# Roots of token norms on six columns instead of 768, spread back by products with the identity

## The edit

Sums of squares are formed with the data as the stationary operand and one column of ones as the moving one, so that they come out by token: 128 tokens on the partitions, one column for each block of 128 tokens. Root and reciprocal work on 6 (or 4) columns. A new function, `spread`, multiplies each such column, broadcast over 128 columns, with the identity, which puts the factors back along the columns on all partitions, in PSUM. In the norms ScalarE copies them to SBUF; in the convolution stage VectorE reads them from PSUM, one step later than before. Each use takes one more PSUM buffer, and the loop of the stage has one step more.

```diff
+            def spread(ps, v, n):
+
+                for t in range(n):
+                    last = mm(ps[:, t * P:t * P + P], v[:, t:t + 1].to_broadcast([P, P]), ident, start=True, stop=True)
+                return last
...
 TensorE, norm
-                    for t0, t1 in ((0, LAT), (LAT, TOK))[:1 if ntok == LAT else 2]:
-                        last = mm(ps[:, t0:t1], ones, sq_n[:, k % 2, t0:t1], start=(k == 0), stop=(k == KC - 1))
+                    for t in range(ntok // P):
+                        last = mm(ps[:, t:t + 1], sq_n[:, k % 2, t * P:t * P + P], ones[:, 0:1],
+                                  start=(k == 0 and t == 0), stop=(k == KC - 1 and t == ntok // P - 1))
...
+                pe.wait_ge(*dve_done.at("rs", l, which))
+                spread(take(pe, "rsb", l, which), small[:, 24:32], ntok // P).then_inc(*filled("rsb", l, which))
...
 TensorE, convolution stage
-                for p in range(15):
+                for p in range(16):
...
-                        for t0, t1 in ((0, LAT), (LAT, TOK)):
-                            last = mm(ps[:, t0:t1], ones, csq[:, j % 2, t0:t1], start=True, stop=True)
+                        for t in range(TT):
+                            last = mm(ps[:, t:t + 1], csq[:, j % 2, t * P:t * P + P], ones[:, 0:1], start=True, stop=True)
                         last.then_inc(*filled("css", l, j))
+                    if p >= 4 and c_order[p - 4] < 8:
+
+                        j = c_order[p - 4]
+                        pe.wait_ge(*dve_done.at("crr", l, j))
+                        spread(take(pe, "cbc", l, j), crr[:, j % 2, :], TT).then_inc(*filled("cbc", l, j))
                     if 5 <= p < 9:
-                        turn_values(("ktok", l, p - 5), kT[:, p - 5, :], dve_done.at("l2", l, p - 1), ktok)
+                        turn_values(("ktok", l, p - 5), kT[:, p - 5, :], read("cbc", l, p - 1), ktok)
...
 ScalarE, norm
-                A(rs_n[:, 0:ntok], pair("ss", l, which)[:, 0:ntok], ACT.Sqrt, scale=1.0 / D, bias=eps[:, 0:1])\
-                    .then_inc(*free("ss", l, which))
+                A(small[:, 24:24 + ntok // P], pair("ss", l, which)[:, 0:ntok // P], ACT.Sqrt, scale=1.0 / D,
+                  bias=eps[:, 0:1]).then_inc(*free("ss", l, which))
+                act.wait_ge(*full("rsb", l, which))
+                A(rs_n[:, 0:ntok], pair("rsb", l, which)[:, 0:ntok], ACT.Copy).then_inc(*free("rsb", l, which))
 ScalarE, convolution stage
-                        A(crr[:, j % 2, :], pair("css", l, j)[:, 0:TOK], ACT.Sqrt, bias=eps[:, 0:1])\
+                        A(crr[:, j % 2, :], pair("css", l, j)[:, 0:TT], ACT.Sqrt, bias=eps[:, 0:1])\
                             .then_inc(*free("css", l, j))
 VectorE, norm
-                V.reciprocal(rs_n[:, 0:ntok], rs_n[:, 0:ntok]).then_inc(*dve_done.mark("rs", l, which))
+                V.reciprocal(small[:, 24:24 + ntok // P], small[:, 24:24 + ntok // P]).then_inc(*dve_done.mark("rs", l, which))
 VectorE, convolution stage (crr now has 6 columns)
                         V.reciprocal(crr[:, j % 2, :], crr[:, j % 2, :]).then_inc(*dve_done.mark("crr", l, j))
-                        dve.wait_ge(*dve_done.at("crr", l, j))
+                    if p >= 4 and c_order[p - 4] < 8:
+                        j = c_order[p - 4]
+                        x = (qT, kT)[j // 4][:, j % 4, :]
+                        dve.wait_ge(*full("cbc", l, j))
                         V.scalar_tensor_tensor(out=x, in0=x, scalar=float(P) ** -0.5 if j < 4 else 1.0,
-                                               in1=crr[:, j % 2, :], op0=ALU.mult, op1=ALU.mult)\
-                            .then_inc(*dve_done.mark("l2", l, j))
+                                               in1=pair("cbc", l, j)[:, 0:TOK], op0=ALU.mult, op1=ALU.mult)\
+                            .then_inc(*free("cbc", l, j))
```

More of the change, by code:

```diff
@@ L158, in program @@
         cacc = r(U0 + 2048, 2, TOK + 8)
-        csq, crr = r(U0 + 6144, 2, TOK), r(U0 + 8192, 2, TOK)
+        csq, crr = r(U0 + 6144, 2, TOK), r(U0 + 8192, 2, TT)
         vT4 = r(12288, 4, TOK)
@@ L565, in _ @@
                         last.then_inc(*filled("gc", l))
-                    if p >= 3 and c_order[p - 3] < 8:
+                    if 3 <= p < 15 and c_order[p - 3] < 8:
                         j = c_order[p - 3]
@@ L926, in _ @@
                         if j not in (4, 5):
-                            act.wait_ge(*dve_done.at("l2", l, c_order[c_order.index(j) - 2] if j > 5 or j in (2, 3) else 6 + j))
-                        A(crr[:, j % 2, :], pair("css", l, j)[:, 0:TOK], ACT.Sqrt, bias=eps[:, 0:1])\
+                            act.wait_ge(*full("cbc", l, j - 2 if j > 5 or j in (2, 3) else 6 + j))
+                        A(crr[:, j % 2, :], pair("css", l, j)[:, 0:TT], ACT.Sqrt, bias=eps[:, 0:1])\
                             .then_inc(*free("css", l, j))
@@ L1060, in norm @@
                 dve.wait_ge(*read("ss", l, which))
-                V.reciprocal(rs_n[:, 0:ntok], rs_n[:, 0:ntok]).then_inc(*dve_done.mark("rs", l, which))
-                dve.wait_ge(*dve_done.at("rs", l, which))
+                V.reciprocal(small[:, 24:24 + ntok // P], small[:, 24:24 + ntok // P]).then_inc(*dve_done.mark("rs", l, which))
                 if which == "fin":
@@ L1215, in _ @@
                             .then_inc(*free("gc", l))
-                    if p >= 3 and c_order[p - 3] < 8:
+                    if 3 <= p < 15 and c_order[p - 3] < 8:
                         j = c_order[p - 3]
-                        x = (qT, kT)[j // 4][:, j % 4, :]
                         dve.wait_ge(*read("css", l, j))
                         V.reciprocal(crr[:, j % 2, :], crr[:, j % 2, :]).then_inc(*dve_done.mark("crr", l, j))
-                        dve.wait_ge(*dve_done.at("crr", l, j))
+                    if p >= 4 and c_order[p - 4] < 8:
+                        j = c_order[p - 4]
+                        x = (qT, kT)[j // 4][:, j % 4, :]
+                        dve.wait_ge(*full("cbc", l, j))
                         V.scalar_tensor_tensor(out=x, in0=x, scalar=float(P) ** -0.5 if j < 4 else 1.0,
-                                               in1=crr[:, j % 2, :], op0=ALU.mult, op1=ALU.mult)\
-                            .then_inc(*dve_done.mark("l2", l, j))
+                                               in1=pair("cbc", l, j)[:, 0:TOK], op0=ALU.mult, op1=ALU.mult)\
+                            .then_inc(*free("cbc", l, j))
                     for name, dst, m in (("ktok", ktok, p - 5), ("vtok", vtok, p - 6)):
@@ L1438, in normed @@
             def normed(l, which, ntok):
-                pool.wait_ge(*dve_done.at("rs", l, which))
+                pool.wait_ge(*read("rsb", l, which))
                 for k in range(KC):
@@ L1479, in _ @@
                             pool.wait_ge(*dve_done.at("nbeta", l))
-                            pool.wait_ge(*dve_done.at("l2", l, 3))
+                            pool.wait_ge(*read("cbc", l, 3))
                             pool.wait_ge(*read("vtok", l, 3))
```

## What the kernel has to compute

```python
def rms_norm(x, gain):
    xf = x.astype(F32)
    y = xf * lax.rsqrt(jnp.mean(xf * xf, axis=-1, keepdims=True) + EPS)
    return (y * gain.astype(F32)).astype(x.dtype)

def l2_norm(x):
    xf = x.astype(F32)
    return (xf * lax.rsqrt(jnp.sum(xf * xf, axis=-1, keepdims=True) + EPS)).astype(x.dtype)

def gdn_features(qkv, beta_raw, a_raw, conv_w, a_log, dt_bias):
    qkv = short_conv(qkv, conv_w)
    q, k, v = jnp.split(qkv, [C_K, 2 * C_K], axis=-1)
    q = l2_norm(heads(q, C_HEADS))     # 4 heads of 128
    k = l2_norm(heads(k, C_HEADS))     # 4 heads of 128
    v = heads(v, C_HEADS)
    ...

# each layer: rms_norm before the mixers (768 tokens) and before the MLP (768, in the last layer 512);
# after the layers one more rms_norm (512)
```

## Where the time went without the edit

| what | value |
|---|---|
| median of 3 runs | 3991.31 us (3991.25 to 4001.45) |
| profiled execution | 3986.6 us, span 3984.7 us |
| busy share of the span | TensorE 86%, VectorE 33%, ScalarE 26%, GpSimd 36% |
| mean granted TensorE clock | 0.92 of full speed |
| convolution stage, layer 0, after the last projection (234 to 264 us) | TensorE busy 6.73 us of 30, VectorE 29.14 us, clock 0.68 |
| same stage, 198 to 234 us | TensorE busy 36.00 us of 36, VectorE 26.62 us, clock 1.00 |

### One profiled run, no edit

One profiled execution on the slowest core, in us unless ns is written; L12 is line 12 of the kernel. 1 busy time (PEld: TensorE's weight loads), 2 busy tenths in 40 slices (PEclk: granted clock), 3 DMA queues, 4 the chain that ended last, 5 costly groups with the idle time before them and its releaser, 6 DMA issues.

```text
span 3984.7 us, 49638 instructions
## 1 busy us (share of the span) xinstructions
PE 3422.0 (86%) x20795; PEld 2806.4 (70%) x20795; DVE 1328.4 (33%) x1789; ACT 1017.7 (26%) x1614; POOL 1444.7 (36%) x1055
## 2 busy tenths in 40 slices
PE   5967779889756999979999987999898559989998
PEld 3857778877534777768888865888776346667886
DVE  3662233214433111232222268444224332123222
ACT  2421112222433111132222233222223321123223
POOL 4222223323688111232222231333234892234443
PEclk6988999999977999989999978999999869999999
DMA  5113331111000222212121220000120003332331
GB/s 185 52 35 125 122 118 37 30 51 43 1 5 5 80 56 64 72 38 64 60 68 59 59 66 25 1 1 1 38 64 22 4 6 96 92 88 79 98 96 60
DMA packets 309356, 225.44 MB, mean 57 GB/s; under 512 B 22224, under 2 KB 282640, under 8 KB 308496
## 3 DMA queue, kind: packets, MB, share of 16 engines
q1 hardware_dynamic: 298992, 207.69, 17.7%
q0 software_dynamic: 10144, 14.59, 1.3%
HBM read 213.78 MB, written 8.57 MB: 56 GB/s over the span
## 4 chain that ended last, share of the span: by engine, by line
PE 75%; POOL 11%; DVE 6%; issue 3%; DMA 3%; ACT 2%; SPq 0%; DVEq 0%; ACTq 0%; POOLq 0%
PE ps L384 16%; PE ps L385 16%; PE ps L386 16%; POOL R L1575 6%; PE ps L715 5%; POOL R L1553 4%; PE ps L609 3%; PE ps L620 3%; DMA wring<-in_w_mod 3%; PE ps L611 3%; PE ps L663 1%; PE ps L506 1%; PE ps L650 1%; PE ps L497 1%; PE ps L667 1%
## 5 line engine op out<-in xcount | busy, mean ns | idle before, releaser
L1434 POOL TENSOR_TENSOR wl<-wring,wh 128x1024 fp32r<-128x1024 f32 x264 | 643.9, 2442 | 1378.2 <-ACT wh L867 1378.1
L384 PE MATMUL ps<-hh,wh 128*128 128x512 f32 (+1 forms) x2592 | 950.1, 367 | 106.5 <-DVE hl L1079 79.0
L385 PE MATMUL ps<-hl,wh 128*128 128x512 f32 (+1 forms) x2592 | 918.9, 355 | 0.0
L386 PE MATMUL ps<-hh,wl 128*128 128x512 f32 (+1 forms) x2592 | 917.6, 354 | 0.0
L384 PEld LDWEIGHTS ps<-hh,wh 128*128 128x128 f32 x2592 | 499.8, 193 | 202.9 <-issue 62.9
L385 PEld LDWEIGHTS ps<-hl,wh 128*128 128x128 f32 x2592 | 500.6, 193 | 73.7 <-issue 9.6
L386 PEld LDWEIGHTS ps<-hh,wl 128*128 128x128 f32 x2592 | 499.4, 193 | 67.8
L867 ACT ACTIVATE wh<-wring 128x1024 fp32r<-128x1024 f32 x264 | 277.6, 1054 | 911.8 <-DMA wring<-in_w_in 463.4
L1575 POOL TENSOR_SCALAR R<-R,stat 128x768 f32<-128x768 f32 (+2 forms) x160 | 269.0, 1693 | 125.9 <-DVE stat L1118 125.4
L385 PE MATMUL ps<-fl,wh 128*128 128x512 f32 (+1 forms) x768 | 274.8, 358 | 0.0
L386 PE MATMUL ps<-fh,wl 128*128 128x512 f32 (+1 forms) x768 | 274.5, 357 | 0.0
(11 more groups left out here) (217 smaller groups left out, 5073.3 us busy)
## 6 DMA issues: line engine op xcount, KB each, us to landing
wring<-in_w_ffn SPq DMA_DIRECT2D x128, 512.0 KB, 3.9
wring<-in_w_in SPq DMA_DIRECT2D x116, 512.0 KB, 3.9
wring<-in_w_mod SPq DMA_DIRECT2D x96, 512.0 KB, 4.7
wring<-in_w_branch SPq DMA_DIRECT2D x48, 256.0 KB, 4.3
wring<-in_w_out SPq DMA_DIRECT2D x16, 512.0 KB, 4.3
x_store<-R POOLq DMA_DIRECT2D x2, 3072.0 KB, 9.6
R<-x_store POOLq DMA_DIRECT2D x2, 3072.0 KB, 10.3
R<-skew POOLq DMA_DIRECT2D x256, 6.0 KB, 1.9
```

The costliest lines, as they stand in the source:

```text
L384: mm(ps[:, t0:t1], ahk, rh[:, k, t0:t1], start=(k == 0), stop=False)
L385: mm(ps[:, t0:t1], ahk, rl[:, k, t0:t1], start=False, stop=False)
L386: last = mm(ps[:, t0:t1], alk, rh[:, k, t0:t1], start=False, stop=(k == kn - 1))
L1434: G.tensor_tensor(slot_view(wl, n % NSPL, l, name, i), w, slot_view(wh, n % NSPL, l, name, i).bitcast(F32), ALU.subtract)\
```

## Timing with the edit

The kernel needs nearly the same time, 0.48% more.

The changed kernel takes 4017.12 us (median of 14 runs, 4007.99 to 4024.78) against 3995.97 us (14 runs) of the kernel before beside it: a ratio of 1.0048, interval 1.0036 to 1.006. It is slower by half a per cent, where 41 us less were forecast.

The account below looks back on a forecast made before the run. TensorE was taken to pace the convolution stage until its last projection, then VectorE; in the norms nothing overlaps the reciprocal. Tails 26 + middles 4 + norms 11 = 41 us off 3991.3 us: 3,950 us, range 3,933 to 3,970.

Parts of the forecast that it names:

- The norms, booked as a gain of 11 us: Five norms: reciprocals of 4.95 us (three) and 3.35 us (two) nearly vanish, a spread and handover come in; 11 us gained.
- The price of a short product: TensorE's products for the sums, six per head in the convolution stage: 0.11 us each at fast rate, 0.21 us at slow.
- The price of a 128-column product: TensorE's spread, six 128 x 128 products: 0.23 us each, about 0.46 us at the slow rate.
- The clock, named as the strongest way to lose: Convolution stage: projections among short products at half rate, seven of 8.3 us a layer, cost 116 us; chance of slower 0.03.
- The tail of the convolution stage, booked at 13 us a layer: After each layer's last projection: four 4.95 us reciprocals leave VectorE's chain; tail ends about 13 us earlier, 26 us for two layers.
- The middle of the stage, booked as 2 us gained: Convolution stage while projections remain: added spreads (1.4 us a head) meet TensorE's waits for VectorE; 2 us a layer, 4 us gained.

Follow-up runs that it names:

- the kernel with wide sums: The changed kernel with the whole 128-column matrix of ones moving in the five norms' sums, instead of one column; 3992.35 us, ratio 0.998 to the kernel before.

## Review

### Why the prediction was wrong

The main cause, stated outright: while TensorE forms the norms' sums of squares as products that move a single column of ones, its granted clock falls to half (in the first norm it never rises), and from there on they run at half speed. In the five norms they took 77.1 us instead of 48.4 us, with the rest of the norm waiting for them, and this outweighs everything that the short reciprocals bring. Moving all 128 columns of the ones, with the same number of products, loads and waits, brought the norms' sums back to 51.2 us, at a clock of 1.00 in four of the five, and the whole time from 4017 us, 1.0048 of the kernel before, to 3992 us, 0.998 of it; the same in the convolution stage too gave 3973 us, 0.994 of it. So the idea was sound, and one operand's width turned it into a loss. Why the granted clock falls under one-column products that follow each other without a pause stays open.

Between the forecast, 41 us less, and the two profiled executions, 28 us more, lie 69 us: 34 us of them in the norms, 22 us in the middle of the convolution stages and 13 us in their tails.

- **The norms, booked as a gain of 11 us: wrong, and this step failed.** The forecast counted the reciprocals that leave and the spread that comes, and nothing for the new form of the sums ahead of them. The part from the end of the sums to the first scaled block did get shorter, by 5.8 us over five norms (30.5 to 24.7 us), and by 10.7 us (to 19.8 us) in the kernel with wide sums, where the spread too runs at full clock: there the 11 us are found. The sums themselves grew by 28.7 us. In all, the norms lost 22.9 us.

- **The price of a short product: read at half.** The prediction took 0.11 us at the fast rate and 0.21 us at the slow one from rows "x4" of 0.45 and 0.85 us. Those are two products each, since a float32 product leaves two records. A product with a 128 x 128 stationary block and few moving columns costs about 0.22 us at 2.4 GHz and 0.43 us at 1.2 GHz, and six of them 1.34 us or 2.56 us. Before, one step of the sums over 768 columns took 1.29 us. So by products alone the new form could gain nothing in the sums, even at full clock; at half clock it lost a factor of two. At the fast clock a step of six products took 1.34 us with one moving column and 1.34 us with 128. The Trainium skill's "TensorE: Matmul & The Clock Gate", Part 2, says under LDWEIGHTS that the time of a stationary load goes by its columns. The equal steps fit a pace set by the loads of 128 columns each; no run here varied the columns of the stationary operand.

- **The price of a 128-column product: right by luck.** The prediction read 0.23 us at the fast rate from 16 records in 3.71 us, and doubled it for the slow rate. Those records are eight products, and the granted clock in that stretch (325.6 to 329.5 us of the kernel before) was 0.50. So 0.46 us was the slow rate itself, and the two slips cancel: six such products, a spread, were booked at 1.4 us and 2.8 us and took 1.50 to 1.66 us at the fast clock and up to 2.93 us at the slow one.

- **The clock, named as the strongest way to lose: the right agent on the wrong products.** The prediction saw that short products let the clock fall, and priced it as projections at half rate, 116 us. The projections hardly suffered: in layer 0 single heads took 8.6 to 10.2 us, against 8.6 to 9.4 us before. The damage was in the sums and the spreads of the norms, where the forecast had no term for it. In the second norm TensorE counted as busy for the whole 11 us from 1717 to 1728 us and was granted 0.50; in the first it was busy without a pause for 20.61 us, and the clock stayed at 0.50. "TensorE: Matmul & The Clock Gate" in the Trainium skill, Part 1, describes a clock that goes by how busy TensorE has been. By the profile's busy times the clock should then have stayed up in the second norm and risen in the first; the measurement differs and decides.

- **The tail of the convolution stage, booked at 13 us a layer: right in mechanism, half in size.** It fell from 30.7 to 24.2 us, 6.5 us. VectorE's chain of 4.95 us reciprocals is gone; in its place stands TensorE's alternation of sums (2.56 us) and spreads (2.91 us) at the low clock. TensorE did not quite stand still in the tail before, as the forecast had it: it was busy for 7.4 of 30.7 us. The forecast allowed for the low clock, but with the short products at half their price: six of them were booked at 1.3 us and took 2.56 us, which over four heads is 5 of the 6.5 us that are missing. With wide sums in the convolution stage the tail was 18.5 us in the first layer and 17.5 us in the second, gains of 12.2 and 13.2 us: the 13 us are there at clocks of 0.91 and 1.00, where the forecast had counted on the low one.

- **The middle of the stage, booked as 2 us gained: wrong.** It lost 9.0 us in layer 0 (163.4 to 172.4 us). The forecast let the spreads fall into TensorE's waits for VectorE. TensorE's idle time did not shrink, 22.4 us before and 23.5 us after: its longest wait for a PSUM buffer there (4.9 us, then 6.2 us) ends at a VectorE copy behind the convolution's taps, and no reciprocal stood in front of it. TensorE's work grew by 7.9 us, mostly by the four spreads, 1.5 to 2.9 us each. Wide sums leave most of this: 170.1 us. Tail and middle together, the convolution stages lost 2.5 us a layer by the traces, and with the change undone in the norms alone the kernel took 4001.81 us, a ratio of 1.0002.

### What to carry to other kernels

Before data becomes the stationary operand to save columns, count the stationary loads: a product with one moving column took the same time here as one with 128 at full clock (1.34 us for six), and a row of them let the granted clock fall to 0.50 for themselves and for the spread behind them (2.93 us instead of 1.60 us). If the narrow result is wanted, let a full-width operand move and read one column of what comes out. And a unit's records in a profile are not always its instructions: check the count against the program before dividing.

### What the runs showed that was not expected

- Adding columns made the products faster: 416 records of the norms' sums took 77.1 us with one moving column and 51.2 us with 128. Stationary loads back to back and without a pause (busy for 16.38 of 17.00 us in the second norm) did not keep the granted clock up: its mean there was 0.63.
- In the first norm the clock did not rise at all in 20.6 us of one-column products (0.50), while it rose within the norm with the sums of the kernel before (mean 0.87 over their 12.13 us) and with those that move 128 columns (0.77 from 51 to 65 us).
- Stretches that no edit touches differ between profiled executions: from layer 0's first recurrence product to its second norm 1437.4 us before and 1437.0 us after, but 1454.0 us in the run with wide sums in the norms. Why was not tried. It is of the size of the scatter of single runs (3984.8 to 4000.2 us in the run with wide sums in the norms), and the reason to compare the stages one by one.
